# A two-layer diffusion trunk on one core: three moves in the order of work on ScalarE and VectorE

## The edit

In the large items ScalarE no longer rounds the tenth slab (number 9) in one go behind the last pair, but in two halves inside the last pair: the first between the copies and the silu of the gate, the second behind the copy of the second product tile. The copy of the next item's row numbers on VectorE moves from the end of the first pair to the third pair, behind the rounding of the low part of slab 6. In the output projection of layer 0 the adds of the first two tiles come ahead of the first two modulation vectors.

```diff
@@ -1485,6 +1485,16 @@
                 act.wait_ge(slab_in[c0 % 4], j * 48 + 16 * (before + c // 4 + 1))
                 A(w_hi[c0 % 3][:], raw[c0 % 4][:], ACT.Copy).then_inc(w_hi_done, 1)
 
+            def hi_item_part(j, c, h):
+
+                c0 = c % ITEM_SLABS
+                before = (28, 28, 0, 0)[c0 % 4]
+                at = slice(4 * h, 4 * h + 4)
+                act.wait_ge(slab_in[c0 % 4], j * 48 + 16 * (before + c // 4 + 1))
+                ins = A(w_hi[c0 % 3][:, at], raw[c0 % 4][:, at], ACT.Copy)
+                if h:
+                    ins.then_inc(w_hi_done, 1)
+
             def experts():
                 def turned(x, t, j):
 
@@ -1534,6 +1544,8 @@
                                 act.wait_ge(gated, j * 8 + (2 * i + m - 1))
                             act.wait_ge(tile_done, j * ITEM_TILES + (t + m + 1))
                             A(tA(m, CAP), hidden_parts(0, m)[1], ACT.Copy).then_inc(copied, 1)
+                        if i == 3:
+                            hi_item_part(j, 9, 0)
                         for m in range(2):
                             act.wait_ge(tile_free[m], half(t + m, j, ITEM_TILES) + 1)
                             A(tA(m, CAP), tA(m, CAP), ACT.Silu).then_inc(silu_done, 1)
@@ -1547,6 +1559,8 @@
                             act.wait_ge(tile_done, j * ITEM_TILES + (t + 2 + m + 1))
                             A(tB(m, CAP), hidden_parts(1, m)[1], ACT.Copy).then_inc(copied, 1)
                             if i == 3:
+                                if m == 1:
+                                    hi_item_part(j, 9, 1)
                                 act.wait_ge(gated, j * 8 + (6 + m + 1))
                                 A(e_hi[:, 6 + m], tB(m, CAP), ACT.Copy).then_inc(prod_hi, 1)
                     def keep_low(n):
@@ -1554,7 +1568,6 @@
                             act.wait_ge(low_added, j * 4 + (n - 1))
                         A(low_half(n), out_bank(P, 1, n)[P // 2:P], ACT.Copy).then_inc(low_copied, 1)
 
-                    hi_item(j, 9)
                     for n in range(4):
                         if n:
                             act.wait_ge(out_done, j * 8 + 2 * n)
@@ -1902,10 +1915,12 @@
                     s = S_OUT[l] + n
                     if s + 1 < S_MOE:
                         lo(s + 1)
-                    if l == 0:
+                    if l == 0 and n:
                         mods(32 + 2 * n, 2)
                     for c in range(2):
                         add_tile(T_OUT[l] + 2 * n + c, 2 * n + c, NMOD * l + 16)
+                    if l == 0 and n == 0:
+                        mods(32, 2)
 
             def ffn():
                 s, t, p, m = S_FFN, T_FFN, P_FFN, 40
@@ -2135,6 +2150,9 @@
                         t = T_W13 + 4 * i
                         if i:
                             lo_item(j, 2 * i + 2)
+                        if i == 2:
+                            dve.wait_ge(slots_in, 16)
+                            keep_from(j + 1)
                         for m in range(2):
                             dve.wait_ge(copied, j * 16 + (4 * i + m + 1))
                             V.tensor_tensor(tA(m, CAP), hidden_parts(0, m)[0], tA(m, CAP), ALU.add).then_inc(tile_free[m], 1)
@@ -2150,9 +2168,6 @@
                             V.tensor_tensor(tB(m, CAP), tB(m, CAP), tA(m, CAP), ALU.mult).then_inc(gated, 1)
                             if i == 3:
                                 hidden_lo(j, 3, (m,))
-                        if i == 0:
-                            dve.wait_ge(slots_in, 16)
-                            keep_from(j + 1)
                     lo_item(j, 9)
                     keep_to(j, SLOT_TILES)
                     for n in range(4):
```

## What the kernel has to compute

```python
for l in range(2):
    sh1, sc1, g1, sh2, sc2, g2 = modulation(cond, w_mod[l], b_mod[l])   # silu(cond) @ w_mod + b_mod, 6 x 1024
    h = rms_norm(x, norm1[l]) * (1.0 + sc1) + sh1
    y = mixer(h)                          # ends in concat(...) @ w_out
    x = x + g1 * y                        # the adds of the output projection
    h = rms_norm(x, norm2[l]) * (1.0 + sc2) + sh2
    x = x + g2 * (swiglu(h) if l == 0 else moe_swiglu(h))

def moe_swiglu(h, router_w, router_b, w1, w3, w2):     # top 2 of 8 experts, hidden width 1024
    ...
    hid = silu(einsum('nd,edf->enf', t, w1)) * einsum('nd,edf->enf', t, w3)
    hid = hid * dense_g.T[:, :, None]
    return einsum('enf,efd->nd', hid, w2)
```

## Where the time went without the edit

| what | value |
|---|---|
| median of 3 runs | 1692.48 us (1690.77 to 1698.54) |
| the profiled execution: its own time, its span | 1697.07 us, 1695.4 us |
| TensorE busy (share of the span) | 1596.4 us (94%) |
| VectorE busy | 1140.3 us (67%) |
| ScalarE busy | 676.6 us (40%) |
| GpSimd busy | 227.7 us (13%) |
| chain of waits that ended last: TensorE, VectorE, issue, ScalarE | 78%, 8%, 5%, 4% |

### Profiler output for the unedited kernel

The page is one execution under the profiler, slowest core; times in us unless marked ns, Lnnn a source line. Parts: engine busy times, 40 slices in busy tenths (PEclk is TensorE's granted clock), DMA queues, the critical chain, the costliest instruction groups (busy, mean ns, idle before and its releaser), DMA issues.

```text
span 1695.4 us, 27172 instructions
## 1 busy us (share of the span) xinstructions
PE 1596.4 (94%) x10297; PEld 1464.0 (86%) x10297; DVE 1140.3 (67%) x1637; ACT 676.6 (40%) x907; POOL 227.7 (13%) x247
## 2 busy tenths in 40 slices
PE   6999889989999999999989899988899999999996
PEld 2999745989999999999989666877899999999996
DVE  5878567875456566656666467435677777878785
ACT  3312355233311221122323445335465566565563
POOL 0000111320000000000400111123121011011021
PEclk9999899989999999999989989998999999999999
DMA  9443100323234444444321000127476676577595
GB/s 376 160 150 128 38 0 1 122 78 126 105 139 150 145 139 165 149 148 139 110 75 50 29 0 1 50 74 289 175 259 218 238 257 221 215 235 260 204 339 165
DMA packets 45038, 251.04 MB, mean 148 GB/s; under 512 B 5612, under 2 KB 6268, under 8 KB 23088
## 3 DMA queue, kind: packets, MB, share of 16 engines
q1 hardware_dynamic: 28016, 192.09, 31.3%
q0 software_dynamic: 16384, 57.83, 10.9%
q10 hardware_dynamic: 576, 0.26, 0.1%
HBM read 237.01 MB, written 13.22 MB: 148 GB/s over the span
## 4 chain that ended last, share of the span: by engine, by line
PE 78%; DVE 8%; issue 5%; ACT 4%; DMA 2%; POOL 1%; SPq 1%; DVEq 0%; ACTq 0%; POOLq 0%
PE pp L720 45%; PE pp L1166 8%; PE popr L956 4%; PE pp L1167 4%; PE pm L720 3%; PE pp L898 2%; PE popr L720 1%; PE pp L1088 1%; DVE w_lo L1941 1%; DMA mod_first<-in_wsh 1%; ACT w_hi L1486 1%; PE pp L1170 1%; DVE spread L1852 1%; DVE dump L1630 1%; PE pm L934 1%
## 5 line engine op out<-in xcount | busy, mean ns | idle before, releaser
L720 PE MATMUL pp<-h_hi,w_hi 128*128 128x320 f32 x1152 | 271.2, 317 | 11.9 <-DVE h_lo L1689 10.6
L720 PE MATMUL pp<-h_lo,w_hi 128*128 128x320 f32 x1152 | 265.3, 312 | 0.0
L720 PE MATMUL pp<-h_hi,w_lo 128*128 128x320 f32 x1152 | 264.8, 311 | 0.0
L1166 PE MATMUL pp<-g_hl,w_hi 128*128 128x384 f32 x784 | 233.4, 360 | 4.5 <-DVE tmpA L2140 4.5
L720 PEld LDWEIGHTS pp<-h_hi,w_hi 128*128 128x128 f32 x1152 | 195.3, 191 | 18.6 <-issue 16.1
L1941 DVE TENSOR_TENSOR w_lo<-raw,w_hi 128x2048 fp32r<-128x2048 f32 x81 | 185.2, 2287 | 28.8 <-ACT w_hi L1486 28.6
L1614 DVE TENSOR_TENSOR w_lo<-raw,w_hi 128x2048 fp32r<-128x2048 f32 x56 | 128.8, 2300 | 107.6 <-ACT w_hi L1230 107.6
L1167 PE MATMUL pp<-g_hl,w_lo 128*128 128x192 f32 x784 | 198.2, 253 | 0.0
L720 PEld LDWEIGHTS pp<-h_lo,w_hi 128*128 128x128 f32 x1152 | 195.6, 191 | 0.0
L720 PEld LDWEIGHTS pp<-h_hi,w_lo 128*128 128x128 f32 x1152 | 195.2, 190 | 0.0
L1230 ACT ACTIVATE w_hi<-raw 128x2048 fp32r<-128x2048 f32 x56 | 107.0, 1911 | 190.3 <-PE pp L720 190.3
(11 more groups left out here) (325 smaller groups left out, 3141.3 us busy)
## 6 DMA issues: line engine op xcount, KB each, us to landing
raw<-in_ws SPq DMA_DIRECT2D x137, 1024.0 KB, 4.8
modraw<-in_wmod POOLq DMA_DIRECT2D x80, 512.0 KB, 3.5
scond<-in_ws SPq DMA_DIRECT2D x27, 1024.0 KB, 4.9
mod_first<-in_wmod SPq DMA_DIRECT2D x4, 1024.0 KB, 16.4
out_y<-tok SPq DMA_DIRECT2D x7, 512.0 KB, 4.9
mod_first<-in_wsh SPq DMA_DIRECT2D x3, 1024.0 KB, 12.6
xT<-in_xT SPq DMA_DIRECT2D x2, 1280.0 KB, 18.8
token_rows<-tok SPq DMA_DIRECT2D x5, 512.0 KB, 3.0
```

What stands on the lines that cost most here:

```text
L720: ins = mm(out[:, at_bank(lo, hi)], x, y[:, lo:hi], start=f, stop=end)
L1166: ins = mm(out, w_hi[c % 3][a], both, start=kt == 0, stop=False)
```

## Measured

Change in run time: -1.0%.

The median fell from 1693.07 us (six runs, 1690.77 to 1698.54) to 1679.63 us (six runs, 1675.38 to 1684.28). The two medians differ by 13.4 us, or 0.8%. The ratio on record, which is not that of the two medians (0.9921), is 0.9899 with a 95% interval of 0.9882 to 0.9915: 1.0% less, or 14 to 20 us of 1693. Why the two differ is not shown, so the gain is 13 to 20 us, and its size within that stays open. The profiled execution of the changed kernel took 1684.28 us, the slowest of its six, with a span of 1682.6 us.

A forecast was written before the change was run, and what follows sets the result against it. The prediction took TensorE to bound the kernel where the change acts, idle only at named waits. Its terms of -7.3, -6.0 and -1.0 us sum to -14.3 us from 1692.5; forecast 1678.5 us, range 1674.0 to 1685.5.

The forecast's parts named there:

- Tenth slab: Large items, second block of the output projection: rounding in halves removes TensorE's 1.1 us wait; -7.3 us in all.
- The forecast's side effect: Large items: the first half delays the silu by about 0.6 us, which nothing on TensorE seems to wait for.
- Row numbers: First large item: later copy removes TensorE's 4.5 us hole and 1.5 us of lower clock behind it; -6.0 us.
- The forecast's two other points: Third pair: the table, there at 1192.7 us, is already in; the gather still has about 10 us to spare.
- Output projection: Layer 0: wait for first adds falls from 2.17 to about 1.1 us, later adds take part back; -1.0 us.
- Reaching the end: Shortened stretches lead straight into the small items, whose slab loads follow the same releases, so the gain reaches the end.
- The other side: Large items: later gating and hidden low parts 1 us an item, late gather another 1 us; 1692 us; within 0.5% 0.12.

## Afterwards

### Why the prediction was right, and where its terms were small

**The main cause** is TensorE's waiting in the seven large items, most of which is gone: of the 17.8 us that the traces show less in the touched stretches, 16.3 us lie there, where TensorE had waited 7.3 us for the tenth slab and 4.5 us for the row numbers and now waits for neither. With the tenth slab's halves alone the kernel took 0.9932 of the time before (0.9910 to 0.9955); with the later copy of the row numbers alone it took 0.9952 (0.9935 to 0.9969); with the new order of the adds alone 0.9994 (0.9981 to 1.0007). Together they took 0.9899 (0.9882 to 0.9915). The forecast was 1678.5 us, 0.8% less, and the median came out at 1679.63 us. The mechanisms were right in the large items and in part in the output projection; each of the three terms was too small, 17.8 us by the traces instead of 14.3 us together. That the median came within 1.1 us of the forecast all the same is partly luck: the six runs of the changed kernel spread over 8.9 us.

*Tenth slab, forecast -7.3 us.* The step was: TensorE waits 1.1 us in each of seven items for the slab's low part, and the earlier halves take all of it. They do: an item became 1.29 us shorter (from 363.57 us to 355.83 us over six), which makes 9.0 us for seven. The 7.3 us were the wait as the matmul's row counts it. The weight load ahead of that matmul had a row of its own in the kernel before, as had the other waits of the large items:

```profile
PEld pm L720 <- DVE w_lo L1941: 8.8, 7, 1.3
PEld pp L1166 <- DVE w_lo L1941: 4.8, 1, 4.8
...
PEld popr L720 <- DVE e_hl L2129: 0.8, 1, 0.8
```

The first row is 1.26 us an item, nearly the whole gain. The forecast's side effect, a silu about 0.6 us later, was there at 0.43 us: the silu started 1.18 us instead of 0.75 us behind the copy ahead of it. TensorE did not wait for it, as was said. ScalarE pays little for two halves: the halves took 1.05 us each, the whole 1.91 us. The Trainium skill ("ScalarE: Activation LUTs", What ACT_TABLE_LOAD costs) gives an instruction with immediate scale and bias a fixed cost beside one per element, 186 ns + 0.833 ns per element; by that, an estimate, the two lengths would take 1.04 and 1.89 us, and the trace agrees.

*Row numbers, forecast -6.0 us.* The step was: a hole of 4.5 us and 1.5 us of lower clock behind it, both only in the first item. With this move alone the first item became 7.4 us shorter up to its second w2 block and the others did not change. What was left out is a second wait in that item: before, TensorE waited another 0.6 us for the low part of the hidden values. With this move alone that wait is gone, and in the runs that keep the hole it is there; that the hole set VectorE back is the likely reason, not a shown one. By the weight loads' rows above the hole was 4.8 us and this wait 0.8 us; with the 1.5 us for the clock that makes 7.1 of the 7.4 us. The forecast's two other points held: the copy met a table that was already there, and the gather, issued at 1198.97 and 1200.29 us in the changed kernel and landing in 11.4 us at the most, came before its transposes at about 1221 us.

*Output projection, forecast -1.0 us.* The step was that the wait for the first adds falls to 1.1 us and the pile-up behind takes part back. The size was near (1.5 us), the way was not. The wait fell from 2.17 us to 0.35 us, since the adds start 0.84 us before TensorE's last matmuls of the pair end; the second pair's adds then cost 1.73 us that were not there before. Net of waits nothing is left. What was gained is the clock, which the forecast said might stay low: in the 10 us from 313 us on it was granted at 0.83 before and at 1.00 after, and 0.17 of 10 us is 1.7 us, near the 1.4 us that TensorE was busy for less in the whole stretch. With one of the two vectors computed ahead of the adds, so that VectorE idles 0.70 us instead of 3.12 us, the second wait is gone and the stretch is 2.0 us shorter still.

*Reaching the end.* It was expected that the shorter stretches carry through the small items to the end. The stretch behind them, from the seventh large item's second w2 block to the end, took 109.05 us before and 110.13 us with the whole change; in the four other kernels it took 110.39 to 111.81 us, the most with the order of the adds alone, which changes nothing in the items. So little if anything was given back there. The touched stretches, which are the output projection of layer 0 and the large items up to that block, lost 17.8 us, the ratio of the runs says 14 to 20 us, the medians 13.4 us. The profiled spans differ by 12.8 us, since 5 us were added in stretches that no edit touches; 2.6 us of them lie ahead of the first touched one, and were in no other profiled kernel.

*The other side.* The feared way to no gain was 1 us an item from later gating and 1 us an item from a late gather. Neither showed: in the changed kernel TensorE is busy for all of the 355.83 us from the first large item's second w2 block to the seventh's.

### What to carry to other kernels

When a wait on the bottleneck engine ends on a two-engine chain (one rounds, the other subtracts), look for idle gaps of the first engine inside the stage before; work cut to the size of such a gap can cost little, here 0.19 us more for two halves (2 x 1.05 us) than for the whole (1.91 us). Move a copy that waits for a transfer to the latest place whose consumers still have slack, even if it waits only once: it holds back everything behind it on its engine. And when work is moved behind a result that is waited for, fill the idle time that opens ahead of it, or the work comes back as the next wait.

### What the runs showed of the hardware

The granted clock fell after some waits and not after others. Behind waits of 4.50 and 2.17 us it was 0.78 over 7 us and 0.83 over 10 us in the kernel before; behind a wait of 3.52 us, in the run with the tenth slab alone, 0.76 over 7 us:

```profile
1194.00:1201.00 7.00, 6.27 (x33) 6.28 (x34) 4.81 (x11) 5.42 (x9) 2.31 (x3) 0.76 0.73 257
```

Behind the waits of 1.1 us in every large item and of 1.73 us in the output projection it stayed at 1.00. Right behind the wait of 4.50 us the matmuls of 384 columns took 0.57 us (1195.49 to 1198.16 us), and 0.36 us from 1199.27 us on; the granted clock has two levels, 1.2 and 2.4 GHz, so these were the lower and then the upper one. So the wait of 2.17 us cost nearly 4 us here, an estimate from the 1.7 us above. With one modulation vector on either side of the adds, which leaves a wait of 0.35 us and the clock at 1.00, the stretch was 3.48 us shorter than before. The Trainium skill ("TensorE: Matmul & The Clock Gate", What's actually happening) says that "the default state is throttled, and activity releases the throttle"; the low clock right behind the holes agrees with it.

In one stretch the wait of the weight loads (8.8 us in seven) gave nearly the time gained (9.0 us) and that of the matmuls (7.3 us) did not.
